# Output projections behind two attention stages: the first tile waits row by row instead of for all rows

**Profiler page.** How to read it: one execution, slowest core, us unless ns; L and a number is a source line. 1 busy time by engine, 2 the same in 40 slices (tenths; PEclk the granted TensorE clock), 3 DMA queues, 4 the chain that set the end, 5 groups by cost and what they waited for, 6 DMA issues and landing times. The chain is left out here.

```text
span 2248.2 us, 33187 instructions
## 1 busy us (share of the span) xinstructions
PE 2123.2 (94%) x13462; PEld 1828.1 (81%) x13462; DVE 1233.0 (55%) x1623; ACT 798.2 (36%) x1299; POOL 676.0 (30%) x314
## 2 busy tenths in 40 slices
PE   5998999999999998998999999999999896999987
PEld 3888888888888886898877888888998685988866
DVE  5885777544465537772854322223789425067762
ACT  4213242221222215443863333223323633255542
POOL 1322323222222222322983444444030223300002
PEclk9999999999999999999999999999998897999999
DMA  8343415233242311232222323333222010221111
GB/s 307 130 151 123 150 46 176 79 103 112 84 156 96 122 57 57 70 67 62 32 58 75 110 88 95 98 94 94 67 84 66 11 57 29 85 65 58 57 46 39
DMA packets 74954, 199.93 MB, mean 89 GB/s; under 512 B 25296, under 2 KB 26576, under 8 KB 74832
## 3 DMA queue, kind: packets, MB, share of 16 engines
q1 hardware_dynamic: 73648, 197.60, 28.1%
q10 hardware_dynamic: 1184, 0.61, 0.1%
HBM read 194.51 MB, written 2.10 MB: 87 GB/s over the span
## 5 line engine op out<-in xcount | busy, mean ns | idle before, releaser
L845 POOL TENSOR_TENSOR WL<-raw,WH 128x1024 fp32r<-128x1024 f32 x215 | 524.4, 2442 | 1282.4 <-ACT WH L942 1282.3
L942 ACT ACTIVATE WH<-raw 128x1024 fp32r<-128x1024 f32 x260 | 273.9, 1056 | 488.3 <-PE ps L2175 458.7
L2175 PE MATMUL ps<-HH,WH 128*128 128x512 f32 (+2 forms) x1560 | 417.7, 333 | 4.2 <-DVE HL L1974 2.5
L2175 PE MATMUL ps<-HH,WL 128*128 128x512 f32 (+2 forms) x1560 | 416.7, 333 | 0.0
L2175 PE MATMUL ps<-HL,WH 128*128 128x512 f32 (+2 forms) x1560 | 415.8, 332 | 0.0
L2175 PEld LDWEIGHTS ps<-HH,WH 128*128 128x128 f32 x1560 | 250.5, 188 | 38.0 <-DVE HL L1974 2.7
L2175 PEld LDWEIGHTS ps<-HL,WH 128*128 128x128 f32 x1560 | 250.4, 188 | 32.0
L2175 PEld LDWEIGHTS ps<-HH,WL 128*128 128x128 f32 x1560 | 250.2, 188 | 30.8
L2175 PE MATMUL ps<-GH,WH 128*128 128x512 f32 (+1 forms) x900 | 268.4, 353 | 3.0 <-issue 3.0
L2175 PE MATMUL ps<-GH,WL 128*128 128x512 f32 (+1 forms) x900 | 268.6, 354 | 0.0
L2175 PE MATMUL ps<-GL,WH 128*128 128x512 f32 (+1 forms) x900 | 267.7, 353 | 0.0
(11 more groups left out here) (288 smaller groups left out, 3407.7 us busy)
## 6 DMA issues: line engine op xcount, KB each, us to landing
raw<-stream SPq DMA_DIRECT2D x260, 512.0 KB, 3.6
ring<-stream SPq DMA_DIRECT2D x80, 512.0 KB, 3.7
ADA<-stream SPq DMA_DIRECT2D x4, 2048.0 KB, 19.2
XT<-rpb SPq DMA_DIRECT2D x128, 24.0 KB, 2.3
XT<-xT SPq DMA_DIRECT2D x1, 2048.0 KB, 8.7
out<-XT SPq DMA_DIRECT2D x8, 256.0 KB, 2.0
V1s<-V SPq DMA_DIRECT2D x6, 256.0 KB, 4.6
XT<-ctxT SPq DMA_DIRECT2D x1, 1024.0 KB, 11.2
```

The source lines that it names most:

```text
L845: nc.gpsimd.tensor_tensor(WL[:, slot, :], raw[:, slot, :], WH[:, slot, :].bitcast(F32), ALU.subtract).then_inc(lo_done[slot], 1)
L942: nc.scalar.activation(WH[:, slot, :], raw[:, slot, :], ACT.Copy).then_inc(hi_done[slot], 1)
L2175: ins = nc.tensor.matmul(pair(g)[:, at], lhs, x[:, k, cols], start=first, stop=last)
```

**Old kernel.**

| | before |
| --- | --- |
| time, median of three | 2253.91 us |
| profiled execution, its own time | 2250.32 us |
| its span | 2248.2 us |
| TensorE matmul busy | 2123.2 us, 94% |
| VectorE busy | 1233.0 us, 55% |
| ScalarE busy | 798.2 us, 36% |
| GpSimd busy | 676.0 us, 30% |
| mean granted TensorE clock | 0.97 |

**Computes.**

```python
# second block: 16 heads side by side make the 1024 rows that na_w_out reads
x = x + gx1 * (_neighbourhood_attention(q, k, v, k_c, v_c, na_rpb[j]) @ na_w_out[j])
x = x + gx2 * _mlp(_modulate(_rms(x, norm_mlp_g[i]), sx2, cx2), mlp_w1[i], mlp_w2[i])
...
# third block: 512 rows of attention, then 512 rows of convolution, make what w_out reads
a = sliding_window_sink_attention(q, k, v, sinks).reshape(b, l, SWA_WIDTH) * jax.nn.silu(g_a)
u = glu_in[..., :CONV_CHANNELS] * jax.nn.sigmoid(glu_in[..., CONV_CHANNELS:])
c = jax.nn.silu(layer_norm(causal_depthwise_conv(u, conv_w, conv_b), ln_g, ln_b))
c = (c @ w_pw2) * jax.nn.silu(g_b)
return jnp.concatenate([a, c], axis=-1) @ w_out
```

**Change tried.**

`project` takes an order of the rows. The first output tile of the projection in the second block waits for `o_ready` ahead of each row k, for k + 1, and ahead of the tile for the last probabilities. The first output tile of the projection in the third block takes the rows in the order 4, 5, 6, 0, 1, 2, 3, 7, and waits ahead of each for what wrote it. The other seven tiles of each are as they were.

```diff
-            def project(g, tile, h, n, depth=KT_D, width=P, col=0, ready=None, q=None, st=0, sg=0, cut=None):
+            def project(g, tile, h, n, depth=KT_D, width=P, col=0, ready=None, q=None, st=0, sg=0, cut=None, order=None):
...
-                    for k in range(depth):
+                    rows = order or range(depth)
+                    for k in rows:
                         if ready is not None:
                             ready(k)
...
-                            first, last = k == 0 and i == 0, k == depth - 1 and i == 2
+                            first, last = k == rows[0] and i == 0, k == rows[-1] and i == 2
...
-            pe.wait_ge(o_ready, KT_D)
+            def attended(k):
+                pe.wait_ge(o_ready, k + 1)
+
+            pe.wait_ge(p_done, 2 * NS)
             for m in range(KT_D):
-                project(GROUP["out2", m], TILE["out2", m], (OH2, OL2), NX)
+                project(GROUP["out2", m], TILE["out2", m], (OH2, OL2), NX, ready=attended if m == 0 else None)
...
-            pe.wait_ge(sw_aready, 5)
-            pe.wait_ge(mix_ready, 8)
+            def branches(k):
+                if k < 4:
+                    pe.wait_ge(sw_aready, 5)
+                else:
+                    pe.wait_ge(mix_ready, k + 1)
...
-                    project(GROUP[kind, m], TILE[kind, m], h, n, cut=kind if m == KT_D - 1 else None)
+                    project(GROUP[kind, m], TILE[kind, m], h, n, cut=kind if m == KT_D - 1 else None,
+                            ready=branches if (layer, m) == (0, 0) else None,
+                            order=(4, 5, 6, 0, 1, 2, 3, 7) if (layer, m) == (0, 0) else None)
```

**Predicted.** TensorE, 94% busy, was taken to bound the kernel. Gaps of 1.4 and 2.5 us sum to 3.9 us, taken from the median and mean of before (2250.0, 2248.3); forecast 2249.2 us, range 2245.5 to 2253.0.

**Outcome.** Change in run time: -0.19%.

| | before | after |
| --- | --- | --- |
| median, 20 executions each | 2254.86 us | 2249.36 us |
| lowest to highest | 2249.3 to 2256.98 us | 2246.03 to 2254.75 us |
| profiled execution, its own time | 2250.32 us | 2246.71 us |
| its span | 2248.2 us | 2244.6 us |
| TensorE matmul busy | 2123.2 us | 2122.6 us |

The ratio of after to before is 0.9981, 95% interval [0.9974, 0.9988], about 4.3 us faster. The two medians of the table lie 5.50 us apart, the spans of the two traces 3.6 us.

What follows compares the result with a forecast made beforehand.

Steps and rivals of the forecast that it cites:

- The third block's gap: TensorE idle between its last work and the third block's projection: all 2.5 us should go, with rows 4, 5, 6 first.
- row 6 was said to be written before the gap: Third block's joint: rows 4, 5, 6 need only the convolution's first three tiles, done before; their 18 matmuls take about 2.2 us.
- The half clock behind that gap: Behind the third block's gap the granted clock falls to 0.50, costing about 1.7 us; none counted as regained.
- a small part for the clock: Whole kernel: an allowance for the clock, given no size of its own, said to be in the 2249.2 us.
- its two starting points: Whole kernel before: the median of its executions, less 3.9 giving 2250.0 us, and their mean 2252.2, less 3.9 giving 2248.3.
- the reason given for leaving the clock out: Third block's joint: the wide attention work before it has gaps as well, so none of the 1.7 us is counted.
- The second block's gap: TensorE idle between the second block's attention and projection: all 1.4 us should go, as rows 0 to 6 start early.
- nothing behind the joint answers to an earlier start: At both joints: an idle gap of TensorE is worth its own length and no more, 1.4 and 2.5 us.
- Sum: Both joints together: 1.4 + 2.5 = 3.9 us, 0.17% of the kernel's time.
- The way to slower: Several later stretches: removed pauses let the clock be cut to half during full work, ending near 2261 us; slower 0.03.
- its four stretches of 1.7 us: Later full work: four stretches at half clock, 1.7 us and more apiece, would eat the gain.

**Why the prediction was right in its sum and not in its parts.**

The prediction was 2249.2 us, within 2245.5 to 2253.0; the median measured was 2249.36. It was a sum of two idle gaps of TensorE, 1.4 us in the second block and 2.5 us in the third, each worth its own length. That the two figures lie 0.2 us apart is luck: the same kernel had a median of 2252.50 us in a second series of 12, and the kernel before 2254.86, 2251.97 and 2252.28 us in three.

The main cause of the measured gain is the third block's part: taking the convolution's rows 4, 5, 6 ahead of the attention's rows shortened the joint and its first output tile from 10.25 to 5.96 us. In the four other traces of kernels without that order this stage took 10.28, 9.70, 9.62 and 8.75 us, in the two others with it 5.97 and 5.96. The times agree: of 42 executions of kernels with that order 19 took less than 2249 us, down to 2245.98, and of 116 without it none. With the third block's part alone the lowest was 2246.21 us, with both parts 2245.98, so the lowest times show nothing of the second block's part.

- The third block's gap would go whole. Right: from the last matmul of the convolution's pointwise product to the first of the projection, start to start, 2.82 us became 0.12. One step of it was wrong without harm: row 6 was said to be written before the gap. It was written 1.37 us after the last pointwise matmul started (1819.64 against 1818.27), and was in time only because rows 4 and 5 kept TensorE busy for 1.46 us. When useless matmuls of rows 4, 5 and 6 were put into the gap of the kernel before, they had to wait 1.23 us for row 6.
- The half clock behind that gap would cost about 1.7 us, and none was counted as regained. This is the term that was mis-sized: it was regained whole. (The prediction speaks of "a small part for the clock" in its 2249.2 us, but that figure is the middle of its two starting points less 3.9 us, 2250.0 and 2248.3, and has no such part.) The first tile's 48 matmuls took 7.43 us before and 5.84 after, 1.59 us. With two useless rows of matmuls in the gap, so that the projection began as late as before and TensorE rested only 1.08 us, the clock stayed full and the stage was 1.50 us shorter. With the rows in natural order 1.97 us of rest stayed, and so did the half clock. At this place it was the last rest that decided: the reason given for leaving the clock out, that the attention ahead has gaps too, did not hold. In the times of the kernel with the two useless rows the 1.5 us are not to be seen (ratio 1.0003 [0.9994, 1.0012]).
- The second block's gap would bring 1.4 us. At its own place it brought 1.5, in every trace of a kernel with that part, and 1.3 us of clock came on top 45 to 60 us behind it. In none of these traces did it reach the end. With that part alone the kernel took 2252.30 us against 2251.97 before, ratio 1.0001 [0.9991, 1.0010], which excludes neither 1.4 us nor nothing. In the four traces with that part the third block's attention, 560 us later, took 99.2, 102.8, 102.8 and 101.3 us at a granted clock of 0.77 to 0.83; in the four traces without it, 96.4 to 96.5 us at 0.84 to 0.86. In these traces this is the step that failed: that nothing behind the joint answers to an earlier start. TensorE's busy time in that stage was 82.5 us before and 90.8 us with the second block's part alone, with the same matmuls, while VectorE's and ScalarE's stayed, so the loss is the clock's. That it follows from the second block's part is suggested by four traces against four, one execution each; three of the four with the loss are of executions slower than their kernel's median (2254.99 to 2260.42 us), the fourth is a fast one (2246.71 us, 2.8 us lost). Why earlier work meets a lower clock there was not tried, and stays open.
- Sum: 3.9 us foretold, 3.67 between the two traces. It is made of -4.29 at the third block's joint, -1.49 at the second block's and -1.27 behind it, +2.83 in the third block's attention, and +0.55 elsewhere. The -1.27 is clock as well, and the prediction had no term for it: 45 to 60 us behind the second block's joint the granted clock was 0.77 in all four traces with that part and 0.66 in all four without. The misses, 1.6 and 1.3 us of clock not counted as regained and some 2.8 us lost in the third block's attention, nearly cancel, and that is luck too.
- The way to slower, that removed pauses let the clock be cut in later stretches of full work, was named and given a chance of 0.03. Something of its kind stands in the traces, though in a stage where TensorE was not in full work (busy 82.5 of 96.4 us before): the third block's attention lost 2.8 us in the trace of after, and 4.9, 6.4 and 6.4 us in the others with the second block's part. It did not make the kernel as a whole slower. The price given for it, near 2261 us, does not follow from its four stretches of 1.7 us, which added to the forecast 2250.0 us give 2256.8.

What stays open is the size of the gain for a long series of executions. Part of the first comparison's 5.5 us between medians lies in its series of before, which was 2.6 to 2.9 us slower than the two later ones. The first comparison gave 0.9981 [0.9974, 0.9988], the repeat with 12 executions 0.9993 [0.9978, 1.0007], and the third block's part alone 0.9994 [0.9983, 1.0005], where its joint and first tile are 4.3 us shorter in the trace. Among executions with a mean granted clock of 0.970 or more the order is plain: before 2250.4 and 2250.5 us, third block's part alone 2247.8, after 2246.6 and 2246.8. But 6 of 20 and 3 of 12 executions of after were among them, against 29 of the 54 executions of before that ran beside the experiments. As the change acts on the clock itself, such a choice of executions can favour one kernel, and these figures are no measure of the gain.

**What to carry to other kernels.**

Where a product sums over rows that different branches write, begin with the rows that are ready, and put the last writer's row last; waiting row by row in the natural order made the joint and its first tile 0.55 us shorter here, the other order 4.29. Price a gap of TensorE with what the granted clock does behind it, from the window rows, and not by its length alone. And in a kernel whose time scatters by 9 us, cut the traces at the same instructions, stage by stage up to the end, to see where a change worth 1 to 4 us acts and where it may be lost again. Take more than one trace for each side, and see whether the profiled execution is a slow or a fast one of its kernel: the work ahead of both joints, which the change does not touch, took 1161.5 to 1165.9 us in the eight traces here.

**What the runs showed of the hardware.**

- The half clock came after TensorE had taken up work again, not in the pause: in the trace of before, the matmuls started at 1820.85, and the windows of 1 us had 1.00 up to 1821, then 0.76, 0.50, 0.50 and 0.54, and 1.00 again from 1825. Rests of 2.54 us (two traces) and 1.97 us at this place were followed by it, rests of 1.08 and 1.23 us and no rest (three traces) were not. The Trainium skill, "TensorE: Matmul & The Clock Gate", section "What's actually happening", says that the default state is throttled and activity releases the throttle. The rows agree in kind: the half clock stands behind a rest, and it ended at about 1825 while TensorE went on working without a pause.
- The mean granted clock went with the time of an execution: the 20 executions of after took 2246.03 us at 0.971 to 2254.75 us at 0.965, with one of 2254.34 us at 0.963.
- The same 660 matmuls of the third block's attention kept TensorE busy for 81.3 us at a granted clock of 0.86, and for 90.8 us at 0.77.
